# A hybrid decoder layer on eight cores: input tiles split over two DMA queues, two weight chunks asked for first, last tile stored in halves

**Profile.** How to read it: one execution, slowest core, us unless ns; L and a number is a source line. 1 busy time by engine, 2 the same in 40 slices (tenths; PEclk the granted TensorE clock), 3 DMA queues, 4 the chain that set the end, 5 groups by cost and what they waited for, 6 DMA issues and landing times.

```text
span 702.6 us, 10394 instructions; the slowest of 8 cores (701.6 to 702.6 us)
## 1 busy us (share of the span) xinstructions
PE 683.6 (97%) x3819; PEld 336.3 (48%) x3880; DVE 441.9 (63%) x531; ACT 358.6 (51%) x567; POOL 89.8 (13%) x178
## 2 busy tenths in 40 slices
PE   7899999999999999999999999999999999999996
PEld 5674444444444444444444444444444444444443
DVE  2686784889889898989992231412403266665665
ACT  4876447685858677685772102012021146545653
POOL 4344701010010101010001011010110111000100
PEclk9999999999999999999999999999999999999999
DMA  8997384040422404040468040340422688676543
GB/s 194 255 244 124 49 124 61 1 61 2 59 27 35 59 2 62 1 60 2 60 102 199 17 60 11 51 60 0 61 26 36 116 166 198 167 156 201 140 124 122
DMA packets 46499, 61.40 MB, mean 87 GB/s; under 512 B 28017, under 2 KB 28337, under 8 KB 46066
## 3 DMA queue, kind: packets, MB, share of 16 engines
q0 software_dynamic: 12240, 25.20, 25.6%
q1 hardware_dynamic: 34210, 35.53, 19.5%
HBM read 69.91 MB, written 9.72 MB: 113 GB/s over the span
## 4 chain that ended last, share of the span: by engine, by line
PE 88%; DMA 6%; DVE 2%; issue 1%; ACT 1%; POOL 0%; SPq 0%; POOLq 0%; DVEq 0%; ACTq 0%
PE psA L487 61%; PE psA L670 8%; PE psA L658 8%; PE psA L453 4%; DMA ylru<-xin 4%; PE psA L495 2%; DMA hT<-ylru 2%; PE psA L686 2%; PE psA L521 2%; PE psA L509 1%; DVE mg L1059 1%; ACT S L707 0%; DVE ylru L972 0%; DVE S L1097 0%; POOL smalls L1270 0%
## 5 line engine op out<-in xcount | busy, mean ns | idle before, releaser
L487 PE MATMUL psA<-hT,ring 128*128 128x512 bf16 x1499 | 336.0, 379 | 2.8 <-issue 0.8
L487 PEld LDWEIGHTS psA<-hT,ring 128*128 128x128 bf16 x1536 | 148.7, 98 | 177.0 <-issue 0.9
L1260 POOL DMA_DIRECT2D ring<-wst x80 | 43.0, 549 | 422.5 <-PE psA L533 214.4
L865 ACT ACTIVATE S<-psA,hb 128x1024 f32<-128x1024 f32 x16 | 17.8, 1115 | 119.7 <-PE psA L487 116.4
L1059 DVE SCALAR_TENSOR_TENSOR mg<-mg,pv 128x1024 f32<-128x1024 f32 x48 | 61.6, 1283 | 6.2 <-ACT mg L783 5.1
L658 PE MATMUL psA<-ring,mg 128*128 128x512 bf16 (+1 forms) x272 | 61.2, 379 | 0.3 <-DVE zy L1206 0.3
L670 PE MATMUL psA<-hT,zy 128*128 128x512 bf16 (+1 forms) x272 | 61.5, 379 | 0.0
L487 PE MATMUL psA<-ylru,ring 128*128 128x512 bf16 x248 | 56.1, 379 | 0.4
L487 PE MATMUL psA<-zy,ring 128*128 128x512 bf16 x248 | 55.2, 379 | 0.6
L1182 DVE SCALAR_TENSOR_TENSOR tsg<-tsg,psA 128x128 f32<-128x128 f32 x8 | 2.3, 288 | 82.4 <-PE psA L495 82.3
L1206 DVE SCALAR_TENSOR_TENSOR zy<-psA,smalls,smp 128x1024 f32<-128x1024 f32 (+1 forms) x17 | 21.8, 1282 | 43.4 <-POOL smalls L1270 43.4
(11 more groups left out here) (124 smaller groups left out, 844.9 us busy)
## 6 DMA issues: line engine op xcount, KB each, us to landing
ring<-wst POOLq DMA_DIRECT2D x80, 256.0 KB, 7.2
yout<-ylru SPq DMA_DIRECT2D x16, 512.0 KB, 5.9
hT<-xin SPq DMA_DIRECT2D x15, 512.0 KB, 5.4
ylru<-xin SPq DMA_DIRECT2D x8, 512.0 KB, 15.9
mg<-xin SPq DMA_DIRECT2D x8, 512.0 KB, 17.7
hT<-wpg POOLq DMA_DIRECT2D x2, 1024.0 KB, 18.2
S<-pin POOLq DMA_DIRECT2D x1, 1056.0 KB, 11.0
wab<-wabx POOLq DMA_DIRECT2D x1, 512.0 KB, 6.9
```

The lines of the kernel that those rows point to most:

```text
L487: m = mm(psA[:, BANKS[key][h], :], lhsT=ring[:, i % NRING, k, :], rhs=src[:, k, c0:c0 + 512], start=(k == 0), stop=(k == KC - 1))
L865: act(out=ta(v), in_=pair(("ma", v)), func=AF.Tanh, scale=0.5, bias=HBMA(c))._wait_ge(pe_ma, v + 1).then_inc(act_ma, 1)
L1260: ge.dma_start(out=ring[:, i % NRING].rearrange("p k n -> p (k n)"), in_=wst[i]).then_inc(d_r[i % NRING], 16)
```

**Timings so far.**

| | us |
|---|---|
| median of 3 runs | 703.79 (703.75 to 704.63) |
| profiled execution | 703.61 |
| its span, slowest core (all cores) | 702.6 (701.6 to 702.6) |
| TensorE busy | 683.6 (97%) |
| VectorE busy | 441.9 (63%) |
| ScalarE busy | 358.6 (51%) |
| GpSimd busy | 89.8 (13%) |

**Task.**

```python
h = rms_norm(x, norm_pre)
proj = h @ w_in
u, v, g_sg, x_lru, g_lru = jnp.split(proj, ...)
z = rms_norm(v.reshape(B, T, SG_HEADS, SG_HEAD_DIM), ...)          # per head group of 256
s = chunk_spatial_mix(z, sg_w, sg_b)
y_sg = u * s * jax.nn.silu(g_sg)
xc, new_conv = causal_conv(x_lru, conv_buf, conv_w, conv_b)
hseq, new_h = rg_lru(xc, h0, ...)
y_lru = hseq * jax.nn.silu(g_lru)
g_a, g_b = jnp.split(jax.nn.sigmoid(h @ w_merge + b_merge), 2, axis=-1)
merged = g_a * (y_sg @ w_branch_sg) + g_b * (y_lru @ w_branch_lru)
x = x + rms_norm(merged @ w_out, norm_post)
x = x + jax.nn.sigmoid(x @ w_ple_gate + b_ple_gate) * (p_l @ w_ple)
```

**Patch.**

- ScalarE's queue asks for x tiles 1, 3, 5 and 7, ahead of its first activation; SyncE's queue keeps 0, 2, 4, 6 and all from 8 on.
- GpSimd asks for chunks 0 and 1 before it builds the identity. TensorE computes the broadcast of the norm weight before it waits for the identity, and the first `warm(8)` is gone.
- The first unit of v is computed by single chunks (128 columns at a time: chunk 0 for both tiles, then chunk 1) instead of by the pair of chunks. Unit 1 runs in one piece behind the transposes of tiles 2 and 3, where its first half stood between them.
- Tile 9 is transposed by TensorE (TDMA is 10), with the copy on VectorE.
- For the last tile, of 64 rows, each half is gated, summed and stored by itself.

```diff
-TDMA = 9
+TDMA = 10
...
-            te.wait_ge(pool_id, 1)
-            warm(8)
             te.wait_ge(dve_const, 1)
             te.wait_ge(d_norms, 16)
             norm_row("npre", 0)
+            te.wait_ge(pool_id, 1)
             warm(16)
             transposes(0)
             warm(8)
             transposes(1)
             warm(16)
-            v_pair(0)
+            for s in range(2):
+                wait_chunk(s)
+                for at in range(2):
+                    wait_hT(te, at)
+                    for k in range(KC):
+                        i = mm(psA[:, BANKS[("v", 0)][0], at * 256 + s * 128:at * 256 + (s + 1) * 128], lhsT=hT[:, k, at * 128:(at + 1) * 128],
+                               rhs=ring[:, s, k, :], start=(k == 0), stop=(k == KC - 1), skip_group_check=True)
+            i.then_inc(pe_v, 1)
             transposes(2)
-            v_quarter(1, 0)
             transposes(3)
-            v_quarter(1, 1)
+            v_pair(1)
             v_pair(2)
...
+            for t in range(1, 8, 2):
+                se.dma_start(out=xt(t), in_=xin[t * 128:(t + 1) * 128, :]).then_inc(d_x[t], 16)
             square_x(0)
...
             norm_v(12)
+            copy_hT(9)
             norm_v(13)
...
+            def out_gate_last(t):
+                n = rows(t)
+                for hf in range(2):
+                    cs = slice(hf * 512, (hf + 1) * 512)
+                    if hf == 0:
+                        ve.wait_ge(d_y[t % 3], 16 * (t // 3))
+                    ve.wait_ge(act_tgt, 2 * t + hf + 1)
+                    stt(out=tgt(t)[0:n, cs], in0=tgt(t)[0:n, cs], scalar=1.0, in1=psA[0:n, p_banks(t)[hf], :], op0=ALU.add,
+                        op1=ALU.mult)._wait_ge(pe_P, 2 * t + hf + 1).then_inc(dve_gp, 1)
+                    stt(out=yv(t)[0:n, cs], in0=tgt(t)[0:n, cs], scalar=0.5, in1=x1(t)[0:n, cs], op0=ALU.mult,
+                        op1=ALU.add)._wait_ge(dve_gp, 2 * t + hf + 1).then_inc(dve_y, 1)
...
+            refill(0)
+            refill(1)
             ge.memset(ident[:], 0.0).then_inc(pool_mask, 1)
...
-            for i in range(6):
+            for i in range(2, 6):
                 refill(i)
...
             load_x(0)
-            load_x(1)
-            for t in range(2, 8):
+            for t in range(2, 8, 2):
                 load_x(t)
...
+            for hf in range(2):
+                cs = slice(hf * 512, (hf + 1) * 512)
+                sp.wait_ge(dve_y, 2 * NT - 1 + hf)
+                sp.dma_start(out=yout[2048:NTOK, cs], in_=yv(NT - 1)[0:64, cs]).then_inc(d_y[(NT - 1) % 3], 16)
```

More of the change, by code:

```diff
@@ L1235, in vector_engine @@
                     out_sum(t + 3)
-                out_gate(t)
+                if t < NT - 1:
+                    out_gate(t)
+                else:
+                    out_gate_last(t)
         def gpsimd_engine():
@@ L1401, in sync_engine @@
                     load_xo(t + 7)
-                sp.wait_ge(dve_y, 2 * t + 2)
-                sp.dma_start(out=yout[t * 128:t * 128 + rows(t), :], in_=yv(t)[0:rows(t), :]).then_inc(d_y[t % 3], 16)
+                if t < NT - 1:
+                    sp.wait_ge(dve_y, 2 * t + 2)
+                    sp.dma_start(out=yout[t * 128:t * 128 + rows(t), :], in_=yv(t)[0:rows(t), :]).then_inc(d_y[t % 3], 16)
+            for hf in range(2):
+                cs = slice(hf * 512, (hf + 1) * 512)
+                sp.wait_ge(dve_y, 2 * NT - 1 + hf)
+                sp.dma_start(out=yout[2048:NTOK, cs], in_=yv(NT - 1)[0:64, cs]).then_inc(d_y[(NT - 1) % 3], 16)
             for s in range(3):
-                sp.wait_ge(d_y[s], 16 * len(range(s, NT, 3)))
+                sp.wait_ge(d_y[s], 16 * (len(range(s, NT, 3)) + (s == (NT - 1) % 3)))
         tensor_engine()
```

**Predicted.** TensorE's unbroken work from about 54 us was taken as the bound, leaving earlier idling and the end. Start -0.4, tiles 2 and 3 about 0, tile 9 -0.6, end -0.7 sum to -1.7 us; with some loss allowed, 702.3 us, range 700.3 to 705.0.

**Effect.**

| | before | after |
|---|---|---|
| median, us (4 runs each, side by side) | 703.86 (703.75 to 704.63) | 707.3 (707.02 to 707.6) |
| span of the slowest core, us | 702.6 (core 2) | 706.0 (cores 3 and 7) |
| spans of all cores, us | 701.6 to 702.6 | 703.3 to 706.0 |

A few executions of any of these kernels run slower throughout on the cores of one die, up to 841 us; the ratios leave them out, the medians do not. All cores are slower than before, by 0.7 to 3.7 us, and two of them, 3 and 7, end at least 1.4 us behind the other six.

What follows compares the result with a forecast made beforehand.

Steps and rivals of the forecast that it cites:

- Some of it may be lost where the new queue takes DMA time: Whole kernel: allowance beside the summed -1.7 us for DMA time taken by ScalarE's new queue; forecast set at 702.3 us.
- The rival: Early v units: three queues share DMA engines, chunks 2 and 3 come 3 to 4 us late; about 705.5 us; slower 0.18.
- The premise that the time can only change in what TensorE idles before 54 us and behind its last matmul: Whole kernel: TensorE works without a break from about 54 us, so only earlier idling and the end can change the time.
- Start, -0.4 us: Before unit 0 of v: chunks asked for about 1 us earlier, less narrow matmuls and x tile 0's shared arrival: -0.4 us.
- The narrow matmuls, put at 0.5 us more: First unit of v: 32 narrow matmuls replace 16 of 256 columns in 1.91 us, costing 0.5 us more.
- Tiles 2 and 3, about 0: Unit 1 of v: tiles come earlier through two queues, but the unit starts only when both are there: about 0.
- Tile 9 by TensorE, -0.6 us: At tile 9: a 1.24 us wait goes, eight transposes of 0.61 us come, tile 10 should be there: -0.6 us.
- End, -0.7 us: Last tile: one of two operations taking 1.28 us together leaves the chain, and the last store is half as large: -0.7 us.

**Why the prediction was wrong.**

It said that the change would bring 1.7 us and forecast 702.3 us, 700.3 to 705.0 us, faster with a chance of 0.50. Measured were 707.3 us, 3.4 us slower than before.

The main cause: x tiles 1, 3, 5 and 7 in a queue of their own take turns on the DMA engines from the queue of the weight chunks, in a stretch in which these engines are fully loaded. The third unit of v (unit 2, the first to use chunks 2 and 3) then waits 2.9 us for chunk 3, and starts at 26.7 us instead of about 22.2 us on the slowest cores. With this part undone and all else kept, the kernel took 703.54 us beside 704.19 us for the kernel before; with this part alone 709.73 us; with two tiles in the new queue instead of four 702.53 us. The chunks' queue had 51.5% of the DMA engines' time from 12 to 22 us before, 36.7% with four tiles in the new queue and 50.1% with two. Putting the requests for chunks 0 and 1 behind the identity again left the time at 707.39 us, so their order does not make the loss.

The steps of the prediction, one by one:

- "Some of it may be lost where the new queue takes DMA time": this is the step that failed. It was given 0.2 us in the forecast, and a rival of its own at 705.5 us with a chance of 0.18. The rival had the mechanism, the chunks, and the place right: chunks 2 and 3, needed at 22.3 us, 3 to 4 us late. The trace of before could have weighed it. By 12 us the chunks' queue had moved 0.36 MB, and at 0.083 MB/us (0.83 MB from 12 to 22 us) four chunks, 1.05 MB, are in at about 20 us, an estimate: 2 us before they are needed. A third queue that takes a third of the turns leaves 0.24 MB by 12 us and 0.055 MB/us from there, and the four chunks are in at about 26.7 us, an estimate from those rows; 25.4 and 26.4 us were measured on cores 2 and 3. With a slack of 2 us this should have been the likeliest case.
- The premise that the time can only change in what TensorE idles before 54 us and behind its last matmul missed that its matmuls there can get slower, and so the price of the rival was too low. On core 3 unit 2 and the eight transposes behind it took from 26.68 to 30.54 us, 3.86 us, where the same work took 2.20 us at full clock before (core 2, 22.23 to 24.43 us): 1.7 us more at a granted clock of 0.53. Core 1, at full clock in the same execution, started unit 2 0.3 us later than core 3 and ended 1.4 us before it. The Trainium skill, TensorE: Matmul & The Clock Gate, "What's actually happening", names the same two levels, 1.2 and 2.4 GHz, and says that the gate follows how busy TensorE has been; on core 3 the trace agrees, with 1.00 before the wait and 0.53 behind it, while core 2, behind a wait as long, stayed at 1.00.
- A fall of the clock was nothing new, but before there was slack behind it. Cores 3, 5 and 7 ran unit 0 in 3.54, 2.89 and 3.17 us in the kernel before and still ended at 702.3, 701.7 and 702.3 us. Core 7 started unit 3 1.7 us later than core 2 (26.12 against 24.43 us) and its last group of matmuls 0.26 us earlier (693.00 against 693.26 us): core 2 had to wait 0.41 us for the copy of tile 6 and 1.24 us for tile 9, and core 7 for neither. In the changed kernel no core waits for a tile or a chunk between unit 2 and 100 us, and a loss at unit 2 counts in full.
- Start, -0.4 us: with chunks 0 and 1 ahead, unit 0 did not start earlier. On the slowest cores it started at 15.45 us before and at 17.20 us after. The new queue makes x tile 0 share its arrival with tile 1, and the first transposes start at 13.57 us instead of 9.93 us. With all x tiles back in SyncE's queue tile 0 was there in time, but unit 0 still started at 15.7 to 16.8 us on the eight cores, against 14.8 to 15.7 us before, behind a later tile 1. The term had the wrong sign, though little hangs on it while chunk 3 is late. The narrow matmuls, put at 0.5 us more, took 0.2 us more where no wait fell among them (1.92 us on core 4 against 1.74 us).
- Tiles 2 and 3, about 0: this was a gain. The waits of 1.21 and 0.87 us in front of the two halves of unit 1 are the same on all eight cores of the kernel before; they are the time of the copy behind each group of transposes, and not the arrival of the tiles. With unit 1 in one piece, the stretch from the transposes of tile 2 to the end of unit 1 takes 3.8 us (19.66 to 23.46 us, with 1.75 us for unit 1's matmuls from 21.71 us) against 5.0 us before (17.19 to 22.23 us).
- Tile 9 by TensorE, -0.6 us: the wait of 1.24 us was read from core 2, the slowest one. Of the other seven cores only core 0 had such a wait, 0.43 us. All eight pay for the eight transposes, 0.45 us. Core 7, 0.26 us ahead of core 2 at the last group of matmuls, had no such wait and only pays. For the slowest of the eight this term is worth about nothing.
- End, -0.7 us: right in direction, too small. From the start of the last gate product to the end of the span the time went from 5.0 to 3.8 us, 1.2 us less. 0.5 us comes from the order of the operations (697.61 to 699.49 us before, 702.17 to 703.57 us after), 0.7 us from the store behind the last sum (3.1 us before, 2.4 us after), which is half as large. In the kernel with two tiles in the new queue this equals the entire gain: its last group of matmuls starts at 693.25 us and that of the kernel before at 693.26 us, each on its slowest core; the later start and the waits that are gone behind it cancel there.

Rows of the kernel before behind these readings, the first two of core 2, the last two of core 7 (start, us, instructions, idle time before):

```profile
24.43 1.91 PE L469 MATMUL psA<-ring,hT 128*128 128x256 bf16 x16
34.62 1.89 PE L453 MATMUL psA<-ring,hT 128*128 128x512 bf16 x8 [0.41 <-ACT hT L713]
...
15.49 3.17 PE L469 MATMUL psA<-ring,hT 128*128 128x256 bf16 x16 [2.08 <-DMA ring<-wst]
26.12 1.91 PE L469 MATMUL psA<-ring,hT 128*128 128x256 bf16 x16
```

The sum on the slowest cores, before core 2 and after core 3, by the starts of the same work: unit 0 starts 1.75 us later and takes 0.7 us longer, with a wait of 0.51 us for its second chunk in it; from there to the end of unit 1 it takes 1.2 us less; then comes the wait for chunk 3, 3.2 us by these starts (2.90 us in the view, in which the ends of matmuls are modelled). So unit 2 starts 4.45 us later (26.68 - 22.23), and it and the transposes behind it take 1.67 us more. From there to the end of the span 2.7 us are won: 0.6 us up to tile 8, mostly the 0.41 us wait for the copy of tile 6, 0.95 us at tile 9, with the transposes paid, and 1.17 us at the end. That is 3.4 us, 706.0 - 702.6. With two tiles in the new queue the late start stayed (unit 2 from about 23.4 us on core 3) and did not lengthen the kernel: behind it TensorE waited for nothing more up to 60 us.

What stays open: how large the share of the half clock is in the 0.4% of the whole. In the profiled execution the six cores at full clock end at 704.6 us at the latest, so 1.4 of its 3.4 us come with the half clock of cores 3 and 7. Filling the wait with 28 small matmuls brought the ratio from 1.0043 to 1.0022, which points to the idling as the reason for the half clock, but two cores still ran unit 2 at half clock, and the two intervals overlap.

**What to carry to other kernels.**

A second queue for the same kind of load does not only add to what it asks for; while the DMA engines are full it takes turns from every other queue, so add up for each queue the bytes that are needed by a certain time and see which has the least slack. Move as many bytes as still land before the first use of what the other queues bring: two tiles made the kernel 0.2% faster, four made it 0.4% slower. And read a wait on several cores before pricing its removal: a wait that only the slowest core shows is worth no more than the distance to the next core. A late wait is also what hides an earlier loss: before, a core that fell behind by 1.7 us was level again after waits that the others had and it had not.

**What the runs showed of the hardware.**

- While two or three queues all had work, the queues of SyncE and GpSimd moved nearly the same number of packets in 10 us, 448 and 451 with two queues and 333 and 335 beside a third, although a packet of the one carries 3.6 KB and one of the other 1.8 KB. The Trainium skill, DMA: Bandwidth & Descriptors, "Queues, rings and completion order", says that each DMA engine takes the queues that have work in turn; by that rule a third queue costs the others up to a third of their turns, and the trace agrees with 451 and 335 packets.
- A third queue raised what the engines moved on core 2 in the first 12 us from 2.00 to 2.57 MB (167 to 214 GB/s), and from 12 to 26 us only from 247 to 260 GB/s.
- TensorE fell to half clock behind idle stretches of about the same length on some cores and not on others: after 2.90 us on core 3 but not after 3.00 us on core 2 in one execution, and with the first part of the wait filled still after 1.95 and 2.08 us on two cores of eight. On core 3 unit 2 and the transposes behind it then took 3.86 us instead of 2.20 us.
